# Norm factors as rows spread by TensorE, and a start in halves, in a hybrid decoder layer on eight cores

## The edit

The factors of the three later norms come from memory as two rows each, one for partition 0 and one for partition 64. TensorE spreads each over 64 partitions by a product with ones; VectorE copies two of the results, ScalarE the third. The first two factors are loaded and spread at the start, after unit 0; the third is spread ahead of the turning of h2. Units 0 and 1, not only unit 0, are loaded, rounded, split and multiplied in halves of 512 columns, and the first four tiles of x, not only two, come as single tiles. ScalarE copies the own rows of x out of the token-wise copy, instead of their own load. One semaphore serves the two small loads of the recurrence.

```diff
-            for k in range(2):
-                sp.dma_start(xin[:, k], x0_in[k]).then_inc(x_in[0] if k else x_first, 16)
-                sp.dma_start(raw_tile(0)[:, 512 * k:512 * k + 512], w0_in[k]).then_inc(
-                    raw_there(0)[0] if k else first_half, 16)
-            for q in range(1, 4):
-                sp.dma_start(at(PG_XIN + q, 1024), xt[q - 1]).then_inc(x_in[q], 16)
+            def load_gain_rows(which, got):
+
+                for half in range(2):
+                    row = slice(OWN * half, OWN * half + 1)
+                    sp.dma_start(gains[row, which], gains_in[half:half + 1, which]).then_inc(got, 16)
+
+            for k in range(4):
+                u, c = k // 2, slice(512 * (k % 2), 512 * (k % 2) + 512)
+                sp.dma_start(xin[:, k], x0_in[k]).then_inc(x_in[k], 16)
+                sp.dma_start(raw_tile(u)[:, c], w0_in[k]).then_inc(raw_there(u)[0] if k % 2 else first_half[u], 16)
+                if k == 1:
+                    load_gain_rows(slice(0, 2), gains_got)
+            for q in range(2, 4):
+                sp.dma_start(at(PG_XIN + q, 1024), xt[q - 2]).then_inc(x_in[2 + q], 16)
                 load_unit(q)
...
-            sp.dma_start(x_tok[:], xo_in).then_inc(xo_got, 16)
-            sp.dma_start(gains[:, 0:2], gains_in[:, 0:2]).then_inc(gains_got, 16)
...
-            sp.dma_start(gains[:, 2], gains_in[:, 2]).then_inc(gain3_got, 16)
+            load_gain_rows(slice(2, 3), gain3_got)
...
             act.wait_ge(own_bk, 1)
             mark(a_.activation(qb[:], own_b, ACT.Exp), qb_exp)
+
+            for half in range(2):
+                step(a_.activation(x_tok[OWN * half:OWN * half + OWN], xtok[OWN:P, 3, 512 * half:512 * half + 512],
+                                   ACT.Copy))
...
             root(1)
+
+            mark(a_.activation(gains[:, 2], pacc[:, 0], ACT.Copy), act_step)
...
+            dve.wait_ge(unit_used, 2)
+            for i in range(2):
+                step(v.tensor_copy(gains[:, i], pown[:, i]))
...
-                    if group == 0 and F:
+                    if group == 0 and F >= 2:
                         pe.wait_ge(h_lo, k + 1)
...
-                    if F == 0:
-
-                        parts = (((0, 0), (h_hi, k + 1), (hi_act if kk else hi_first, 1)), ((0, 1), (h_lo, k + 1)),
-                                 ((1, 0), (lo_dve if kk else lo_first, 1)))
+                    if F < 2:
+
+                        parts = (((0, 0), (h_hi, k + 1), (hi_act if kk else hi_first, F + 1)), ((0, 1), (h_lo, k + 1)),
+                                 ((1, 0), (lo_dve if kk else lo_first, F + 1)))
...
+            def spread_gain(i, bank):
+                for half in range(2):
+                    row = slice(OWN * half, OWN * half + 1)
+                    mm(bank[OWN * half:OWN * half + OWN], ones[row, 0:OWN], gains[row, i], start=True, stop=True)
...
-            for u in range(3):
-                full_unit(0, u)
+            full_unit(0, 0)
+
+            pe.wait_ge(gains_got, 32)
+            for i in range(2):
+                spread_gain(i, pown[:, i])
+            full_unit(0, 1)
+            full_unit(0, 2)
...
+            pe.wait_ge(gain3_got, 32)
+            spread_gain(2, pacc[:, 0])
             turn_h2(0)
```

More of the change, by code:

```diff
@@ L113, with trunk @@
 PLACES = landing_places()
-def trunk(nc, x0_in, w0_in, xt, xs_in, xo_in, wu, par_in_, gains_in, rgw_in_, first_in, out):
+def trunk(nc, x0_in, w0_in, xt, xs_in, wu, par_in_, gains_in, rgw_in_, first_in, out):
     with ExitStack() as ctx:
@@ L235, in trunk @@
         raw_in = {page: sem(f"raw_in{page}") for page in sorted({place[0] for place in PLACES})}
-        x_in = [sem(f"x_in{i}") for i in range(4)]
+        x_in = [sem(f"x_in{i}") for i in range(6)]
         xs_got = [sem(f"xs_got{i}") for i in range(4)]
-        par_in, rgw_in, xo_got, gains_got, gain3_got, first_got = (
-            sem(n) for n in ("par_in", "rgw_in", "xo_got", "gains_got", "gain3_got", "first_got"))
+        par_in, rg_in, gains_got, gain3_got = (sem(n) for n in ("par_in", "rg_in", "gains_got", "gain3_got"))
         out_sent = sem("out_sent")
-        x_first, first_half, hi_first, lo_first = sem("x_first"), sem("first_half"), sem("hi_first"), sem("lo_first")
+        first_half = [sem(f"first_half{i}") for i in range(2)]
+        hi_first, lo_first = sem("hi_first"), sem("lo_first")
         const_ready = sem("const_ready")
@@ L316, in load_unit @@
                     sp.wait_ge(unit_used, U_V + event[1] + 1)
-                sp.dma_start(raw_tile(U), wu[U - 1]).then_inc(raw_there(U)[0], 16)
-            for k in range(2):
-                sp.dma_start(xin[:, k], x0_in[k]).then_inc(x_in[0] if k else x_first, 16)
-                sp.dma_start(raw_tile(0)[:, 512 * k:512 * k + 512], w0_in[k]).then_inc(
-                    raw_there(0)[0] if k else first_half, 16)
-            for q in range(1, 4):
-                sp.dma_start(at(PG_XIN + q, 1024), xt[q - 1]).then_inc(x_in[q], 16)
+                sp.dma_start(raw_tile(U), wu[U - 2]).then_inc(raw_there(U)[0], 16)
+            def load_gain_rows(which, got):
[10 more added lines that the diff above has]
+                sp.dma_start(at(PG_XIN + q, 1024), xt[q - 2]).then_inc(x_in[2 + q], 16)
                 load_unit(q)
@@ L330, in _ @@
                 load_unit(U)
-            sp.dma_start(rgw, rgw_in_).then_inc(rgw_in, 16)
-            sp.dma_start(first[:], first_in.partition_broadcast(P)).then_inc(first_got, 16)
+            sp.dma_start(rgw, rgw_in_).then_inc(rg_in, 16)
+            sp.dma_start(first[:], first_in.partition_broadcast(P)).then_inc(rg_in, 16)
             for U in range(U_G, U_OUT):
                 load_unit(U)
-            sp.dma_start(x_tok[:], xo_in).then_inc(xo_got, 16)
-            sp.dma_start(gains[:, 0:2], gains_in[:, 0:2]).then_inc(gains_got, 16)
             for U in range(U_OUT, U_UP + 16):
@@ L455, in _ @@
             act.wait_ge(par_in, 16)
-            for k in range(2):
-                act.wait_ge(x_in[0] if k else x_first, 16)
+            for k in range(4):
+                u, c = k // 2, slice(512 * (k % 2), 512 * (k % 2) + 512)
+                act.wait_ge(x_in[k], 16)
                 mark(a_.activation(hhi[:, k], xin[:, k], ACT.Identity, scale=gain0[:, k:k + 1]), h_hi)
[L459 to L463, removed]
+                act.wait_ge(*(raw_there(u) if k % 2 else (first_half[u], 16)))
+                mark(a_.activation(whi[:, u, c], raw_tile(u)[:, c], ACT.Copy), hi_act if k % 2 else hi_first)
+            for q in range(2, KT // 2):
+                act.wait_ge(x_in[2 + q], 16)
                 for k in (2 * q, 2 * q + 1):
@@ L734, in _ @@
                                             ALU.mult, ALU.subtract), h_lo)
[L735 to L739, removed]
+                if k < 4:
+                    u, c = k // 2, slice(512 * (k % 2), 512 * (k % 2) + 512)
+                    dve.wait_ge(hi_act if k % 2 else hi_first, u + 1)
+                    mark(v.tensor_tensor(low_tile(u)[:, c], raw_tile(u)[:, c], whi[:, u, c].bitcast(F32), ALU.subtract),
+                         lo_dve if k % 2 else lo_first)
                 elif k % 2 == 0:
@@ L935, in _ @@
             after()
-            dve.wait_ge(first_got, 16)
+            dve.wait_ge(rg_in, 32)
             starts = [b.rearrange("p j (c n) -> p j c n", n=OWN)[:, :, :, 0] for b in (rg_a, rg_m)]
@@ L988, in _ @@
             mark(v.tensor_tensor(sums_lo[:], sums, sums_hi[:].bitcast(F32), ALU.subtract), s_lo)
-            dve.wait_ge(gains_got, 16)
-            dve.wait_ge(xo_got, 16)
             step(v.tensor_tensor(g12, gains[:, 0], gains[:, 1], ALU.mult))
@@ L1038, in _ @@
             root_inverse(1)
-            dve.wait_ge(gain3_got, 16)
             for half in range(2):
@@ L1064, in full_unit @@
                 F = 4 * group + u
-                if F:
+                if F >= 2:
                     wait_unit(FULL_UNITS[F])
@@ L1227, in rg_products @@
                 if j == 0:
-                    pe.wait_ge(rgw_in, 16)
+                    pe.wait_ge(rg_in, 32)
                     pe.wait_ge(full_read, 8)
@@ L1471, in _build @@
     nc = bass.Bass("TRN2", target_bir_lowering=False, dynamic_dma_scratch_size=1024)
-    shapes = {"x0": (2, P, S), "w0": (2, P, 512), "xt": (3, P, 2 * S), "xs": (4, P, D), "xo": (P, 512),
-              "wu": (NU - 1, P, 1024), "par": (P, 45), "gains": (P, 3, 512), "rgw": (P, 2, 4, OWN), "first": (2, S // OWN)}
+    shapes = {"x0": (4, P, S), "w0": (4, P, 512), "xt": (2, P, 2 * S), "xs": (4, P, D),
+              "wu": (NU - 2, P, 1024), "par": (P, 45), "gains": (2, 3, 512), "rgw": (P, 2, 4, OWN), "first": (2, S // OWN)}
     args = [nc.dram_tensor(f"in_{k}", s, F32, kind="ExternalInput").ap() for k, s in shapes.items()]
@@ L1486 @@
     units = _weight_units(a(w_in), a(w_branch), a(w_out), a(w_up), a(w_down))
-    w0 = np.ascontiguousarray(units[0].reshape(P, 2, 512).transpose(1, 0, 2))
-    wu = np.ascontiguousarray(units[1:])
```

(9 more changed lines are left out.)

## The program it belongs to

```python
def rms_norm(x, gain):
    inv = lax.rsqrt(jnp.mean(x * x, axis=-1, keepdims=True) + EPS)
    return x * inv * gain

h = rms_norm(x, ln_gains[l, 0])
proj = h @ w_in[l]                       # 1024 x 7168
# y_a: causal conv of width 4, then a gated linear recurrence (RG-LRU)
# y_b: stick-breaking attention, 8 heads of 64
# y_c: HGRN2, 4 heads, 128x128 state, with its own norm and gate
merged = (sigmoid(gate_a) * (y_a @ w_branch[l, 0])
          + sigmoid(gate_b) * (y_b @ w_branch[l, 1])
          + sigmoid(gate_c) * (y_c @ w_branch[l, 2]))
x = x + rms_norm(merged @ w_out[l], ln_gains[l, 1])
h2 = rms_norm(x, ln_gains[l, 2])
m = jnp.square(jax.nn.relu(h2 @ w_up[l])) @ w_down[l]       # 1024 -> 4096 -> 1024
x = x + rms_norm(m, ln_gains[l, 3])
```

## Where the time went without the edit

| what | value |
|---|---|
| median of 3 runs | 261.26 us (258.18, 261.26, 281.57) |
| the profiled execution | 259.03 us, its slowest core's span 257.4 us |
| spans of the cores | 254.9 to 257.4 us |
| granted TensorE clock, mean of each core | 0.984 to 0.993 |
| busy: PE, PEld, DVE, ACT, POOL | 243.1, 164.1, 114.5, 111.9, 18.1 us |
| DMA | 79.50 MB, mean 309 GB/s |
| load of the factors of two norms (gains) | 512 KB |
| load of the factors of the third norm | 256 KB |
| load of the own rows of x (x_tok) | 256 KB |
| weight units in full size | 139 loads of 512 KB, median 15.4 us from issue to landing |
| TensorE's longest wait | 4.8 us, once, for VectorE's low part of unit 1 |
| its wait for h2 | 1.2 us, once |

### Its profile

How to read it: one execution, slowest core, us unless ns; L and a number is a source line. 1 busy time by engine, 2 the same in 40 slices (tenths; PEclk the granted TensorE clock), 3 DMA queues, 4 the chain that set the end, 5 groups by cost and what they waited for, 6 DMA issues and landing times.

```text
span 257.4 us, 4479 instructions; the slowest of 8 cores (254.9 to 257.4 us)
## 1 busy us (share of the span) xinstructions
PE 243.1 (94%) x1544; PEld 164.1 (64%) x1544; DVE 114.5 (44%) x180; ACT 111.9 (43%) x172; POOL 18.1 (7%) x47
## 2 busy tenths in 40 slices
PE   5939999999999999999999999999979999999993
PEld 5628877777663336998888988855543333466662
DVE  1367445997998876089926129012341000000002
ACT  4287759993327674996222193541021111100001
POOL 3002730004030100000000010100000000000000
PEclk9988999999999999999999999999999999999998
DMA  6998899999999999999999979999999999999941
GB/s 150 267 344 276 271 313 331 315 342 337 343 316 299 333 335 342 338 336 329 283 329 358 329 285 329 309 320 332 331 344 335 320 344 331 315 340 341 332 183 42
DMA packets 22774, 79.50 MB, mean 309 GB/s; under 512 B 2784, under 2 KB 3040, under 8 KB 22752
## 3 DMA queue, kind: packets, MB, share of 16 engines
q1 hardware_dynamic: 22608, 79.19, 93.7%
q10 hardware_dynamic: 144, 0.02, 0.1%
HBM read 78.94 MB, written 0.26 MB: 308 GB/s over the span
## 4 chain that ended last, share of the span: by engine, by line
PE 90%; DMA 4%; ACT 1%; DVE 1%; issue 1%; SPq 1%; DVEq 0%; ACTq 0%
PE pown L1134 19%; PE pacc L1092 8%; PE pacc L1093 8%; PE pacc L1094 8%; PE pacc L1154 7%; PE pc L1154 5%; DMA arena<-in_wu 4%; PE pown L1107 4%; PE pacc L1134 3%; PE pown L1154 2%; PE pacc L1237 2%; PE pacc L1280 2%; PE pacc L1281 1%; PE pacc L1282 1%; PE pown L1123 1%; PE pown L1094 1%
## 5 line engine op out<-in xcount | busy, mean ns | idle before, releaser
L1092 PE MATMUL pacc<-hhi,whi 128*128 128x512 f32 x88 | 35.9, 408 | 5.1 <-DVE low L728 4.8
L1093 PE MATMUL pacc<-hlo,whi 128*128 128x512 f32 x88 | 35.0, 398 | 0.0
L1094 PE MATMUL pacc<-hhi,low 128*128 128x512 f32 x88 | 34.8, 396 | 0.0
L1134 PE MATMUL pown<-arena 128*64 128x512 f32 x128 | 28.8, 597 | 0.4 <-ACT arena L688 0.4
L1044 DVE TENSOR_TENSOR arena<-pacc,gains 128x256 f32<-128x256 f32 x1 | 0.4, 425 | 53.4 <-ACT arena L680 53.4
L1134 PE MATMUL pown<-arena,hown 128*64 128x512 f32 x96 | 23.9, 601 | 0.0
L1154 PE MATMUL pacc<-arena 128*64 128x256 f32 x160 | 23.8, 380 | 0.0
L1092 PEld LDWEIGHTS pacc<-hhi,whi 128*128 128x128 f32 x88 | 16.8, 191 | 9.9 <-issue 6.5
L728 DVE TENSOR_TENSOR low<-arena,whi 128x1024 fp32r<-128x1024 f32 x15 | 18.1, 1220 | 9.0 <-ACT whi L447 9.0
L447 ACT ACTIVATE whi<-arena 128x1024 fp32r<-128x1024 f32 x15 | 15.6, 1054 | 12.5 <-PE pacc L1094 10.3
L1094 PEld LDWEIGHTS pacc<-hhi,low 128*128 128x128 f32 x88 | 16.9, 193 | 3.7
(11 more groups left out here) (282 smaller groups left out, 409.6 us busy)
## 6 DMA issues: line engine op xcount, KB each, us to landing
arena<-in_wu SPq DMA_DIRECT2D x139, 512.0 KB, 15.4
arena<-in_xs SPq DMA_DIRECT2D x4, 512.0 KB, 18.6
arena<-in_xt SPq DMA_DIRECT2D x3, 512.0 KB, 11.8
arena<-in_x SPq DMA_DIRECT2D x2, 256.0 KB, 4.0
arena<-in_w SPq DMA_DIRECT2D x2, 256.0 KB, 4.8
gains<-in_gains SPq DMA_DIRECT2D x1, 512.0 KB, 17.2
arena<-in_rgw SPq DMA_DIRECT2D x1, 256.0 KB, 15.9
x_tok<-in_xo SPq DMA_DIRECT2D x1, 256.0 KB, 16.4
```

Of the source, the lines that this page charges most:

```text
L1092: mm(bank, left[0], right[0], start=(k == 0), stop=False)
L1093: mm(bank, left[0], right[1], start=False, stop=False)
L1094: last = mm(bank, left[1], right[0], start=False, stop=(k == KT - 1))
L1134: last = mm(bank[OWN * half:OWN * half + OWN], tile, raw_tile(U)[:, 512 * half:512 * half + 512], start=(k == 0), stop=(k == n_k - 1))
```

## Measured

Change in run time: -0.71%.

Over 20 runs of each, all counted, the median fell from 260.12 to 257.94 us. The ratio of the changed kernel to the one before is 0.9929, 95% interval 0.9904 to 0.9954: 0.7% faster, some 1.8 us of 259. In some executions the cores of one die hold a lower clock and the kernel takes about 280 us; these are left out of all ratios, and so are a few of about 262 us (four of the 32 of the kernel before in the first series of experiments, with one core at a mean clock of 0.974 or 0.978 in each), so that the ratios rather understate the gain.

A forecast was written before the change was run, and what follows sets the result against it. After its start the kernel was taken as bound by TensorE, with the DMA engines almost as full. From 259.7 us, 3.2 came off, with 3 to 3.5 kept at the start and 0 to 0.5 of extra costs: 256.5 us, range 253.3 to 259.8.

The forecast's parts named there:

- The order of events in the start: At the start: unit 1's pairs there by about 13 us, unit 1 begun at about 14, TensorE waiting in unit 3.
- The sum: Whole kernel: 259.7 us, the mean of the two lower times before, less 3.2 is 256.5 us.
- the 3 to 3.5 us: TensorE's lead kept after the start, once waits for loads that come no earlier take part of it back.
- a lead of some 5: TensorE at the start: unit 1 begins 3 us early, and avoided slow matmuls add 1.5 to 2 us.
- keep the weights ahead: DMA side: 1.0 MB less of 79.5 MB at 329 GB/s is 3.2 us, so weights stay ahead of TensorE.

The follow-up runs named there:

- the first four experiments: Four kernels: before plus constant products in the gap, ratio 0.998; changed with old start, 1.0012; before with new start, 0.9915; changed with spreading products behind unit 1, 0.9969.

## Review

### Why the prediction came out as it did

**The outcome and its main cause.** The kernel became 0.7% faster (ratio 0.9929, interval 0.9904 to 0.9954; medians 260.12 and 257.94 us). The cause is the new start: unit 1, the second weight tile, is now loaded, rounded and multiplied in halves with single tiles of x, so that TensorE no longer waits for it. With this new start alone on the kernel before, the ratio was 0.9915 (0.9889 to 0.9942), all of the gain. With the rest of the change and the old start (the factors as rows, their spreading products and the copied rows of x) it was 1.0012 (0.9971 to 1.0054), no gain that shows. Halves and single tiles of x were not tried apart.

**What held.** The forecast was 256.5 us with a range of 253.3 to 259.8, and 257.94 lies within. That says little for the sizes: the range of 6.5 us held no gain at all, 259.7 us, as well. The order of events in the start was right, as core 3, the slowest of the changed kernel's profiled execution, shows it: the two halves of unit 1 ready at 12.2 and 13.6 us (12 to 13 was said of the first), spreading products of 1.8 us in the gap behind unit 0 (1.93 measured), unit 1 from about 14 us (14.13), then a wait for the diagonal of the token norms inside unit 3, the fourth tile (0.78 us). The third factor's products did fit in the wait for h2, the input of the MLP behind its norm, which shrank from 1.2 to 0.2 us.

**The step that failed: the gain was sized from the slowest core.** The sum took 3.2 us off, out of the 3 to 3.5 us that TensorE was said to keep of a lead of some 5; the measured gain is some 1.8 us. Even between the slowest cores of the two profiled executions the lead was smaller: 3.9 us at the third tile, for which TensorE now waited 0.47 us (24.25 to 20.34 us), and 2.8 us at the second group of full units, where the evictions began at 33.43 us and not at about 32.8. The slowest core had started unit 1 at 17.11 us after a wait of 4.8 us. The seven others had started it at 14.21 to 15.37 us, and for half of the cores the second group began at 32.9 us already. Unit 1's start at 14.13 us is worth 3 us to the one and 0.1 to 0.3 us to cores 0 and 3. In the means of the profiled executions the second group began 0.7 us earlier, on the latest core 2.4 us (37.06 to 34.63). The same shows at the end: the slowest core's span was 257.6 us in the mean of 27 executions before and 255.8 us in that of 11 after, in another series, less 1.8 us; the mean of all cores went from 255.4 to 254.7 us, less 0.7 us. The change trims the late cores; the four that had been on time began the second group at 32.9 us before, and the mean core after it at 33.6. The kernel is timed by its slowest core, so that is what counts, but the slowest core of one execution is a drawn extreme, and another takes its place.

**What makes a core late before.** On four of eight cores of the kernel before (waits for unit 1 of 2.0, 2.1, 2.8 and 4.8 us) the granted clock then fell to half for some microseconds; their second group began at 34.73 to 37.06 us, that of the four without at 32.88 to 32.96. The cores without had waited 1.2 to 2.0 us in one piece. The page of the Trainium skill "TensorE: Matmul & The Clock Gate" (section on the clock gate, Part 1) states that a gate sets the clock by how busy TensorE has been of late, with two levels, 1.2 and 2.4 GHz; the matmuls here agree, 0.43 us apart at the lower and 0.23 at the higher. Eight matmuls at the lower cost some 1.6 us, which is part of core 6's lateness and most of that of two others: their second group was 1.8 and 2.2 us late, their unit 1 only 0.6 and 1.0. With the new start no core showed half clock in the first 38 us. Filling the gap with products of constants removed it in the profiled execution too, but the ratio was only 0.998 (0.9949 to 1.0011).

How much of the gain is clock and how much earlier work stays open. The slowest core's mean clock was 0.986 in the 27 executions of before and 0.990 in those of the changed kernel, of the new start alone and of the filled gap alike. Over 256 us, 0.004 is about 1.1 us, an estimate that takes TensorE as busy throughout. At that same clock the slowest core's span was 255.8, 255.5 and 257.0 us: the filled gap lacks 1.2 to 1.5 us, part of which its own constants can cost, 1.95 us of work where some cores had waited only 1.2 to 1.8.

**Where the rest went: the products were counted as free.** The prediction put the spreading of two rows, four products of 1.8 us in all, into the gap behind unit 0, the first tile. It was a gap only while unit 1 came late. With halves, unit 1 is ready when unit 0 ends: with the new start alone it began at 13.01 us on core 0, right behind it. So the products delay everything behind them, less the waits that they replace. Mean begin of the second group: 32.5 us with the new start alone, 33.6 with the change, 33.6 with the products moved behind unit 1, 32.7 with the products left out and all the rest kept. That is some 0.9 to 1.1 us of a possible gain of 1.8 us in that mean, by one profiled execution of each kernel. Loads scatter in it: ScalarE began to round the third tile at 17.2 to 18.1 us on cores 0 to 3 of the changed kernel and at 15.3 to 16.0 on the others. In the kernel's time the loss is not clear of noise: 0.9915 and 0.9929 with intervals that overlap, and 0.3 us between the slowest cores' mean spans. The same page of the Trainium skill (Part 3, packing small matmuls) states that matmuls on separate row and column groups of the array run at the same time. The trace agrees: the four products are eight matmuls of 0.59 us or more, which start in pairs and together take 1.93 us.

**The smaller load.** 1.0 MB less of 79.5 MB was said to keep the weights ahead, and not added to the sum. Nothing speaks against leaving it out: with the smaller load, its products and its copies on the old start the kernel gained nothing (ratio 1.0012), and with all bytes loaded the new start alone gained 0.85%. The kernel with the smaller load and without the first two factors' products gave a single time (257.44 us), so that a small worth of the load stays open.

**A second loss, later.** Between the two slowest cores the lead of 2.74 us behind the output projection (190.13 and 187.39 us) has shrunk to 1.1 us at the end of their spans (257.4 and 256.3). The first eight matmuls after the short waits for h2, in the chains that ended last, before (core 6) and after (core 3):

```profile
193.26 1.94 PE pown L1134 x8
```

```profile
190.52 3.30 PE pown L1149 x8
```

The granted clock between 180 and 200 us is 1.00 on the first and 0.91 on the second; 3.30 less 1.94 is 1.36 us. Before, five of the eight cores had 0.91 in that stretch, after six. It is a second reason why one core of one execution against another says little. And it may take back part of what an early start gains: in the profiled executions of both kernels and of the first four experiments, 33 of the 41 cores that kept full clock in the start had half clock for a while near 190 us, but only 2 of the 7 that had lost it in the start. Cores 1 and 5 of the kernel before, 1.8 and 2.2 us late at the second group, ended at 255.2 and 255.5 us, next to 254.9 to 255.7 on the four that had been on time. Why the two losses rarely fall on one core is not shown.

### What to carry to other kernels

Where eight cores run the same program and the slowest sets the time, read the first stage on all of them before sizing a gain: a wait of 4.8 us on the slowest was 1.2 to 2.8 us on the rest, and what is won is the distance between the late core and the next one. Two parts of a change that use the same gap can't both have it: work put into a wait of TensorE is free only until the wait is removed. A part that saves bytes and one that saves a wait are to be tried one at a time; here one carried all the gain, and the other cost about a microsecond of the start and showed no gain of its own.

### What was not expected of the hardware

- Cores with the same instructions and loads differ by 2.9 us in the begin of unit 1 (14.21 to 17.11 us) in one execution, although the cores looked at (0, 1, 6 and 7) issue its load at 3.37 to 3.38 us.
- Waits of TensorE of 2.0 to 2.8 us were followed by half clock on three cores, while a wait of 2.0 us on another core was not.
- With the products of the third factor in it, the wait for h2 fell from 1.2 to 0.2 us, and still six of eight cores had a mean granted clock of 0.91 between 180 and 200 us.
